# Mixing attention of a two-block fp32 network on one Trainium2 core: values as the stationary operand, two heads in two column halves; shared-key attention in pairs of heads; output laid by features

## The chip, the core and the metric

One core of one Trainium2 chip. The time is the device time of the whole program in microseconds (us), the median of three runs. TensorE multiplies (stationary operand loaded by LDWEIGHTS, the other one streamed), VectorE and ScalarE work on SBUF and PSUM, POOL is the fourth engine, SyncE (SP) issues most DMAs. Each engine runs its own list of instructions in order and waits on semaphores of the others.

## The reference, cut to what matters

The program is one long chain for 512 tokens of width 1024: a first block (gated delta rule, dilated attention, two feed-forward layers), then a second block of two layers. Each of these two layers has a mixing stage between its input and its output products; the change is in this stage alone.

```
qa, ka, va, zb, qc, kc, vc = split_cols(h @ w_in, IN_SIZES)     # 6 local heads, gate, 6 query / 2 key heads of 64
o_a = neighbourhood_attention(qa, ka, va, ka_x, va_x, rpb)       # local window + 256 context keys, one softmax
o_b = spatial_gating(gelu(zb), w_s, b_s, g_sgu)
o_c = gqa_latent(q_c, k_c, vc, kc_x, vc_x)                       # 512 + 256 keys, each key head serves 3 query heads
y = concat(rms_norm(o_a, g[:384]), rms_norm(o_b, g[384:640]), rms_norm(o_c, g[640:])) @ w_o
```

The first layer (l = 0) does the same for 256 context tokens, whose attention is over the 256 context keys alone.

## The kernel before

All heavy products of the program split fp32 operands into a rounded part and a rest (fp32r) and add three products; the attention of the mixing stage is in plain fp32, where one matmul is two passes in the trace.

The stage is a software pipeline over a list of steps that `mix_steps` (L3006) makes. A step holds one or two jobs; a job is one head and one tile of 128 queries. The list: for each of three pairs of local heads 4 local steps (two heads, 256 local and 256 context keys each) and, in the first layer, 2 context steps (two heads, 256 keys); then the shared-key part: in the first layer 6 steps of two heads for the context tokens, then for each of 4 query tiles 6 single steps, one head each, with 512 + 256 keys. That is 48 steps in the first layer and 36 in the second.

`pe_attention` (L1352) does at iteration n: side work, the scores of step n (L1364; two heads in the two halves of the rows), the turning of the exponentials of step n-2 by transposes against the identity (`tp`, L400, L403), and the values of step n-3 (`mm`, L390, L392): there the turned exponentials (128 keys x 128 queries) are stationary and 64 columns of V are streamed, so that the output has queries on the partitions. `dve_attention` (L1391) takes the maxima (L1403, or with the bias L1409), the negated maximum over both banks (L1414), copies what lies over 512 columns of a turned tile (L1424), adds the denominators (L1434), takes the reciprocal (L1436) and scales the output of each head (L1439). `act_attention` (L1445) copies turned tiles of step n-2, then does the Exp of step n. PSUM is a ring of eight banks taken in turn by `bank`; taking one waits for the reader of what it held.

Side work is hung on step numbers by `side_steps` (L3214): the spatial gating; the second layer's modulation in the first layer's stage (`pe_mod`, L1488, and its transposes; `mods_at(3, 12)`: half a unit at steps 12 and 13, 15 and 16, ...); behind the local heads `act_group` (L3100), which squares and adds the gated part and the local part, token by token, takes 1/rms, `dve_group` scales, `pe_back` (L3126, L3132) turns the tiles of 128 features back so that features lie on the partitions, and `act_back` copies them with the gain; `act_third`, `dve_third`, `pe_third`, `act_third_out` do the same for each finished query tile of the shared-key part. POOL and VectorE split the results into rounded part and rest for the output products (`pool_third`, L3194; `dve_third_low`, L3199; L453). The last query tile's share of this lies in the output stage, and `pool_norm_weights` (L988, with L1031) stands behind it on POOL. Side work precedes the rest of an iteration on each engine.

The start of the stage waits for the bias of the heads (POOL, L3051); TensorE fills that wait with 19 matmuls of no use (`pe_keep_busy`, L395, L398).

Of the kernel before, what the change touches and what calls it, by code (L numbers as in the profile page):

```python
# [8 lines left out]
F32 = mybir.dt.float32  # L9
# [143 lines left out]
class Ring:  # L153
# [7 lines left out]
    def begin(self):  # L161
        self.i, self.held, self.kept = 0, [None] * len(self.tiles), set()
# [8 lines left out]
    def take(self, *name):  # L171
        while self.i % len(self.tiles) in self.kept:
# [5 lines left out]
        return self.tiles[s], before  # L178

# [96 lines left out]

class Norm:
# [16 lines left out]
def build(nc, a, out):  # L294
    ctx = ExitStack()
    with ctx:
# [27 lines left out]
        banks = [ctx.enter_context(nc.psum_tensor(f"ps{i}", [128, 512], F32))[:, :] for i in range(8)]  # L324
# [49 lines left out]
        def bank(*name):  # L374
            ps, before = PS.take(*name)
            if before:
                pe.wait_ge(*at("ps", *before))
            return ps

# [957 lines left out]
        def attn_l(n, e):  # L1337
            return MIX["L"][n % 3][:, 512 * e:512 * e + 768 - 256 * e]

        def attn_p(n, e):  # L1340
            return MIX["P"][n % 2][:, 512 * e:512 * e + 768 - 256 * e]

        def mod_row(l):
            return MOD_ROW[l]

# [3 lines left out]
        def width(job):  # L1349
            return sum(w for _, w, _ in job[0])  # L1350

        def pe_attention(tag, steps_, side, ready):  # L1352
            for nm in ready:
                pe.wait_ge(*at(*nm))
            for n in range(len(steps_) + 3):
                side(n)
                if n < len(steps_):
                    for b in range(len(steps_[n][0][0])):
                        pss = [bank(tag, n, e, "score", b) for e in range(len(steps_[n]))]
                        parts = len(steps_[n][0][0][b][0])  # L1360
                        for i in range(parts):
                            for e, job in enumerate(steps_[n]):
                                q, k, off = job[0][b][0][i]
                                t = pe.e.matmul(pss[e][:, off:off + int(np.prod(k.shape[1:]))], q, k, start=True, stop=True)  # L1364
                                if i == parts - 1:
                                    t.then_inc(*pe.done("score", tag, n, e, b))
                if 0 <= n - 2 < len(steps_):
                    m = n - 2
                    for e, job in enumerate(steps_[m]):
                        nb = width(job) // 128  # L1370
                        for c in range(0, nb, 4):
                            k = min(4, nb - c)
                            ps = bank(tag, m, e, "turn", c)
                            if m == 0 and e == 0:
                                pe_keep_busy((tag, m, e, "turn", c), 19)
                            pe.wait_ge(*at("exp", tag, m, e))
                            tp([(ps[:, i * 128:(i + 1) * 128], attn_l(m, e)[:, (c + i) * 128:(c + i + 1) * 128])
                                for i in range(k)]).then_inc(*pe.done("turned", tag, m, e, c))
                    pe.mark("l read", tag, m)
                if n >= 3:  # L1380
                    m = n - 3
                    ps = bank(tag, m, "value")
                    for e, job in enumerate(steps_[m]):
                        vals = job[1]
                        for c in range(0, len(vals), 4):
                            pe.wait_ge(*at("p", tag, m, e, c))
                        t = mm(ps[:, 64 * e:64 * e + 64], [(attn_p(m, e)[:, i * 128:(i + 1) * 128], v)
                                                           for i, v in enumerate(vals)])
                    t.then_inc(*pe.done("value", tag, m))

        def dve_attention(tag, steps_, side):  # L1391
            for n in range(len(steps_) + 3):
                side(n)
                if n < len(steps_):
                    for e, (banks_, _, _, bias_ready) in enumerate(steps_[n]):
                        m = stats(n, e)
                        for b, (_, w, bias) in enumerate(banks_):
                            ps = PS.of(tag, n, e, "score", b)[:, 0:w]
                            dve.wait_ge(*at("score", tag, n, e, b))
                            if n >= 4:  # L1400
                                dve.wait_ge(*at("out", tag, n - 4))
                            if bias is None:
                                dve.e.reduce_max(m[:, b:b + 1], ps, AX).then_inc(*dve.done("max", tag, n, e, b))  # L1403
                                continue
                            if n >= 3:
                                dve.wait_ge(*at("l read", tag, n - 3))
                            dve.wait_ge(*at(*bias_ready))
                            halves = lambda z: z.rearrange("p (a b) -> p a b", a=2)
                            dve.e.tensor_tensor_reduce(halves(attn_l(n, e)[:, 0:w]), halves(ps), bias, 1.0, 0.0 - 3e38,  # L1409
                                                       A_, ALU.max, m[:, b:b + 1]).then_inc(  # L1410
                                *dve.done("ps", tag, n, e, "score", b))
                            dve.mark("max", tag, n, e, b)
                        dve.wait_ge(*at("max", tag, n, e, len(banks_) - 1))
                        dve.e.tensor_reduce(m[:, 3:4], m[:, 0:len(banks_)], AX, ALU.max, negate=True).then_inc(  # L1414
                            *dve.done("top", tag, n, e))
                if 0 <= n - 2 < len(steps_):
                    m = n - 2
                    for e, job in enumerate(steps_[m]):
                        nb = width(job) // 128
                        for c in range(4, nb, 4):  # L1420
                            dve.wait_ge(*at("turned", tag, m, e, c))
                            if m >= 2:
                                dve.wait_ge(*at("value", tag, m - 2))
                            dve.e.tensor_copy(attn_p(m, e)[:, c * 128:nb * 128],  # L1424
                                              PS.of(tag, m, e, "turn", c)[:, 0:(nb - c) * 128]).then_inc(
                                *dve.done("ps", tag, m, e, "turn", c))
                            dve.mark("p", tag, m, e, c)
                if n >= 3:
                    j = n - 3
                    for e, (banks_, _, o, _) in enumerate(steps_[j]):  # L1430
                        m = stats(j, e)
                        dve.wait_ge(*at("exp", tag, j, e))
                        if len(banks_) > 1:
                            dve.e.reduce_sum(m[:, 4:5], m[:, 4:4 + len(banks_)], AX).then_inc(*dve.done("den", tag, j, e))  # L1434
                            dve.wait_ge(*at("den", tag, j, e))
                        dve.e.reciprocal(m[:, 3:4], m[:, 4:5]).then_inc(*dve.done("rden", tag, j, e))  # L1436
                        dve.wait_ge(*at("rden", tag, j, e))
                        dve.wait_ge(*at("value", tag, j))
                        dve.e.tensor_scalar(o, PS.of(tag, j, "value")[:, 64 * e:64 * e + 64], m[:, 3:4], None, M).then_inc(  # L1439
                            *dve.done("out", tag, j, e))  # L1440
                    dve.mark("ps", tag, j, "value")
                    dve.mark("out", tag, j)
                dve.mark("step", tag, n)

        def act_attention(tag, steps_, side):  # L1445
            for n in range(len(steps_) + 3):
                side(n)
                if 0 <= n - 2 < len(steps_):
                    m = n - 2
                    for e, job in enumerate(steps_[m]):  # L1450
                        k = min(4, width(job) // 128)
                        act.wait_ge(*at("turned", tag, m, e, 0))
                        if m >= 2:
                            act.wait_ge(*at("value", tag, m - 2))
# [3 lines left out]
                if n < len(steps_):  # L1458
                    if n >= 3:
                        act.wait_ge(*at("l read", tag, n - 3))  # L1460
# [2336 lines left out]
```

## Time and profile before

| what | value |
|---|---|
| median of 3 runs | 3434.24 us (3433.84 to 3436.61) |
| the profiled execution's own time | 3435.35 us |
| its span, first to last instruction | 3433.5 us |
| TensorE busy | 3340.9 us, 97% |
| VectorE, ScalarE, POOL busy | 1622.6, 1169.9, 332.8 us |
| mean granted TensorE clock | 0.992 |
| instructions | 43010 |

The profiled execution is 1.1 us above the median. Busy time says how much of the span an engine works; where TensorE is busy without a gap, only its own work counts. TensorE's records overlap, since they contain the flow through the array: the pace is read from one start to the next. The granted clock is given as a share of 2.4 GHz; 0.5 is the lower level, 1.2 GHz.

### The profile page before, as it was taken

How to read it: one execution, taken by the hardware profiler on the slowest of the kernel's cores; microseconds unless marked ns; L12 is line 12 of the kernel's file. 1: busy time of each engine (PE TensorE's matmuls, PEld its weight loads, DVE VectorE, ACT ScalarE, POOL GpSimd, SP SyncE). 2: the span in 40 equal slices, each digit the busy share in tenths (PEclk: the TensorE clock that was granted, in tenths of full speed). 3: DMA queues.
4: the chain of work that ended last, by engine and by line, in shares of the span. 5: the costliest groups of instructions: out<-in, count | busy, mean ns of one | idle time of the engine just before them, and what ended most of it. 6: DMA issues, size and time to landing. Idle time of an engine off the chain costs nothing.

```text
span 3433.5 us, 43010 instructions
## 1 busy us (share of the span) xinstructions
PE 3340.9 (97%) x18154; PEld 2757.9 (80%) x18154; DVE 1622.6 (47%) x2778; ACT 1169.9 (34%) x2014; POOL 332.8 (10%) x566
## 2 busy tenths in 40 slices
PE   7999999999999999999999999999999999999999
PEld 5887978887888878887887677888887787777886
DVE  5747544444543554354237645433444426544444
ACT  6547332222443522222236533211112336432212
POOL 1101000000210010001000014100001301021000
PEclk9999999999999999999999999999999999999999
DMA  3102032232226323222224421222111222012421
GB/s 134 50 25 74 1 98 74 94 127 86 77 75 232 135 101 108 74 74 84 74 73 158 166 74 49 74 74 74 43 32 68 47 62 84 25 50 86 136 74 37
DMA packets 190545, 282.02 MB, mean 82 GB/s; under 512 B 18952, under 2 KB 121864, under 8 KB 190224
## 3 DMA queue, kind: packets, MB, share of 16 engines
q1 hardware_dynamic: 188176, 272.19, 23.6%
q10 hardware_dynamic: 2176, 7.08, 0.6%
q8 instruction: 143, 2.34, 0.3%
q14 instruction: 50, 0.41, 0.0%
HBM read 274.01 MB, written 2.10 MB: 80 GB/s over the span
## 4 chain that ended last, share of the span: by engine, by line
PE 89%; ACT 4%; DVE 3%; POOL 2%; issue 1%; DMA 1%; ACTq 0%; DVEq 0%; POOLq 0%; SPq 0%
PE ps L789 10%; PE ps L791 10%; PE ps L790 10%; PE ps L507 6%; PE ps L508 6%; PE ps L509 6%; PE ps L820 5%; PE ps L821 5%; PE ps L822 5%; PE ps L403 4%; PE ps L392 3%; PE ps L1364 3%; PE ps L582 2%; PE ps L583 2%; PE ps L584 2%; ACT U L412 1%
## 5 line engine op out<-in xcount | busy, mean ns | idle before, releaser
L412 ACT ACTIVATE R<-ring 128x2048 fp32r<-128x2048 f32 (+4 forms) x285 | 401.7, 1421 | 1005.0 <-PE ps L791 352.1
L789 PE MATMUL ps<-R,R 128*128 128x512 f32 (+1 forms) x1760 | 651.6, 370 | 8.5 <-DVE R L1277 3.8
L790 PE MATMUL ps<-R,R 128*128 128x512 f32 (+1 forms) x1760 | 648.9, 369 | 0.0
L791 PE MATMUL ps<-R,R 128*128 128x512 f32 (+1 forms) x1760 | 648.8, 369 | 0.0
L507 PE MATMUL ps<-R,R 128*128 128x512 f32 (+1 forms) x1016 | 399.3, 393 | 19.5 <-DVE ringlo L603 10.6
L789 PEld LDWEIGHTS ps<-R,R 128*128 128x128 f32 x1760 | 332.5, 189 | 69.7 <-DVE R L1277 4.5
L508 PE MATMUL ps<-R,R 128*128 128x512 f32 (+1 forms) x1016 | 382.7, 377 | 0.0
L509 PE MATMUL ps<-R,ringlo 128*128 128x512 f32 (+1 forms) x1016 | 382.0, 376 | 0.0
L791 PEld LDWEIGHTS ps<-R,R 128*128 128x128 f32 x1760 | 332.4, 189 | 55.6
L790 PEld LDWEIGHTS ps<-R,R 128*128 128x128 f32 x1760 | 332.5, 189 | 54.6
L725 DVE TENSOR_TENSOR R<-ring,R 128x2048 fp32r<-128x2048 f32 x88 | 203.8, 2317 | 304.4 <-ACT R L412 304.3
L820 PE MATMUL ps<-R,R 128*128 128x512 f32 (+1 forms) x880 | 327.9, 373 | 0.9 <-DVE X L3527 0.9
L603 DVE TENSOR_TENSOR ringlo<-ring,R 128x1024 fp32r<-128x1024 f32 (+3 forms) x153 | 176.6, 1163 | 315.5 <-ACT R L412 315.4
L821 PE MATMUL ps<-R,R 128*128 128x512 f32 (+1 forms) x880 | 324.6, 369 | 0.0
L822 PE MATMUL ps<-R,R 128*128 128x512 f32 (+1 forms) x880 | 324.4, 369 | 0.0
L412 ACT ACTIVATE U<-ps 128x512 f32<-128x512 f32 (+4 forms) x332 | 174.4, 544 | 364.1 <-PE ps L403 216.8
L851 DVE TENSOR_TENSOR U<-SQ,ps 128x512 f32<-128x512 f32 (+1 forms) x110 | 69.5, 632 | 405.8 <-PE ps L791 380.2
L507 PEld LDWEIGHTS ps<-R,R 128*128 128x128 f32 x1016 | 195.2, 192 | 75.5 <-issue 14.8
L508 PEld LDWEIGHTS ps<-R,R 128*128 128x128 f32 x1016 | 195.5, 192 | 35.8 <-issue 4.6
L509 PEld LDWEIGHTS ps<-R,ringlo 128*128 128x128 f32 x1016 | 195.0, 192 | 35.5
L864 POOL CAST R<-U 128x512 fp32r<-128x512 f32 (+1 forms) x110 | 63.1, 573 | 1428.6 <-DVE U L851 1428.6
L820 PEld LDWEIGHTS ps<-R,R 128*128 128x128 f32 x880 | 166.3, 189 | 36.4 <-issue 7.6
(285 smaller groups left out, 4822.4 us busy)
## 6 DMA issues: line engine op xcount, KB each, us to landing
ring<-in_w_mod SPq DMA_DIRECT2D x24, 2048.0 KB, 8.1
ring<-in_ffn_w_in SPq DMA_DIRECT2D x44, 1024.0 KB, 12.1
ring<-in_w_ffn_in SPq DMA_DIRECT2D x44, 1024.0 KB, 12.3
ring<-in_ffn_w_out SPq DMA_DIRECT2D x10, 2048.0 KB, 7.9
ring<-in_w_ffn_out SPq DMA_DIRECT2D x10, 2048.0 KB, 8.3
ring<-in_dil_w_in SPq DMA_DIRECT2D x9, 2048.0 KB, 7.8
ring<-in_gdn_w_in SPq DMA_DIRECT2D x8, 2048.0 KB, 8.8
ring<-in_w_o SPq DMA_DIRECT2D x6, 2048.0 KB, 8.3
```

The costliest lines, as they stand in the source:

```text
L412: return act.e.activation(o, i, fn, **kw)
L507: pe.e.matmul(ps[:, 0:x.n], hi[:, k, :], x.hi[k], start=(k == 0), stop=False)
L508: pe.e.matmul(ps[:, 0:x.n], hi[:, k, :], x.lo[k], start=False, stop=False)
L509: return pe.e.matmul(ps[:, 0:x.n], lo[:, k, :], x.hi[k], start=False, stop=(k == p.kt - 1))
L603: dve.e.tensor_tensor(p.pick(ring_lo[i]), p.pick(ring[i]), hi, SUB).then_inc(*dve.done("w lo", p.tag, p.n))
L725: dve.e.tensor_tensor(WI[p][1], ffn_in_half(tag, c, p, ring), WI[p][0], SUB).then_inc(*dve.done("wi lo", tag, c, p))
L789: pe.e.matmul(ps, w[0], x[0], start=(k == 0), stop=False)
L790: pe.e.matmul(ps, w[0], x[1], start=False, stop=False)
L791: t = pe.e.matmul(ps, w[1], x[0], start=False, stop=(k == 7))
L820: pe.e.matmul(ps[:, 0:n], w[0], x[0], start=(k == 0), stop=False)
L821: pe.e.matmul(ps[:, 0:n], w[0], x[1], start=False, stop=False)
L822: t = pe.e.matmul(ps[:, 0:n], w[1], x[0], start=False, stop=(k == 1))
```

## The change

A step is now always two jobs (`Step`, `Job`). What changes:

- Values (`pe_values`): V (128 keys x 64) is stationary, the turned exponentials (128 columns of queries) are streamed; head 0 writes partitions 0 to 63 of one bank, head 1 partitions 64 to 127, their matmuls in turn. The output has features on the partitions and queries in columns, in `RAW`. Since the reciprocal of the denominator then belongs to a column, two more matmuls spread it (the reciprocals as stationary operand, repeated over 64 columns, against the identity); VectorE copies that row and multiplies (`dve_out`).
- Shared-key steps of the latents: two heads at once (one of each key head), 768 keys each, 12 steps for 24 in each layer. The scores lie in three neighbouring banks (0 to 2 or 3 to 5 in turn); head 0 has its 512 keys first, head 1 its 256 context keys. They are computed in two halves, each with 512 columns of one head beside 256 of the other; all else takes banks 6 and 7 in turn (`PS.limit(6, 7)`). In such an iteration the order on TensorE is: first turned chunk, scores half 0, second chunk, values, scores half 1, side work, third chunk.
- One maximum, one Exp (768 wide) and one accumulated denominator for each head; the maxima of both heads are negated by one instruction ("top"), for which both Exps wait. The Exp of step n-1 is done in ScalarE's iteration n (before: of step n).
- Norms of the local and shared-key parts by features: ScalarE squares, TensorE adds over the partitions with a matrix of ones in fp32 (`pe_local_sum`, `pe_third_sum`), ScalarE takes Ln and Exp of a whole tile, VectorE multiplies with gain and 1/rms. The transposes back remain for the gated part only (2 of 5). The squares of the local part stand on ScalarE in one block with those of the gated part, at the iteration behind the local heads.
- Modulation units start at step 3 (`mods_at(3, 3)`); `w_o` and the gain are read in the order of the new layout, `w_o` in three DMAs for one.

```diff
-                        t = mm(ps[:, 64 * e:64 * e + 64], [(attn_p(m, e)[:, i * 128:(i + 1) * 128], v)
-                                                           for i, v in enumerate(vals)])
+        def pe_values(tag, m):
+            jobs, P = step_jobs(tag, m), attn_p(tag, m)
+            ps = bank(tag, m, "value")
...
+            for i in range(n):
+                for e, job in enumerate(jobs):
+                    o = job.w * e + 128 * i
+                    pe.e.matmul(ps[64 * e:64 * e + 64, 0:128], job.values[i], P[:, o:o + 128], start=(i == 0),
+                                stop=(i == n - 1))
+            pe.wait_ge(*at("rden", tag, m))
+            for e in range(2):
+                t = pe.e.matmul(ps[64 * e:64 * e + 64, 128:256], stats(m, e)[:, 3:4].broadcast_to([128, 64]), ident,
+                                start=True, stop=True)
```

```diff
+                    if n == first_wide(tag):
+                        PS.limit(6, 7)
+                    for c in chunks[:1]:
+                        pe_turned(tag, n - 2, c)
+                    if n < n_steps:
+                        pe_wide_scores(tag, n, 0)
+                    for c in chunks[1:2]:
+                        pe_turned(tag, n - 2, c)
+                    pe_values(tag, n - 3)
+                    if n < n_steps:
+                        pe_wide_scores(tag, n, 1)
+                    side(n)
+                    for c in chunks[2:]:
+                        pe_turned(tag, n - 2, c)
```

```diff
                 if n == n1:
-                    act_group(l, 1, at("step", tag, n - 1))
-                if n == n1 + 1:
-                    act_group(l, 2, at("step", tag, n - 1))
+                    act_gated_norm(l, at("step", tag, n - 1))
+                    for s in range(2 - l):
+                        act_local_squares(l, s, at("step", tag, n - 1))
...
-        MODS_0, MODS_1 = mods_at(1), mods_at(3, 12)
+        MODS_0, MODS_1 = mods_at(1), mods_at(3, 3)
```

How the order of instructions moves. On TensorE, in the middle of the second layer's shared-key part, two single steps before (L1364 scores, L403 turns, L392 values) and one pair after (L1413 scores, L434 turns, L1445 values, L1449 the reciprocals):

```order
11253 L1364 MATMUL ps<-U 128x512
11254 L1364 MATMUL ps<-U 128x256
11255 L403 MATMUL ps<-KC,U 128x128 x6
11256 L392 MATMUL ps<-U 128x64 x6
11257 L1364 MATMUL ps<-U 128x512
11258 L1364 MATMUL ps<-U 128x256
11259 L403 MATMUL ps<-KC,U 128x128 x6
11260 L392 MATMUL ps<-U 128x64 x6
```
```order
11263 L434 MATMUL ps<-KC,U 128x128 x8
11264 L1413 MATMUL ps<-U 128x512
11265 L1413 MATMUL ps<-U 128x256
11266 L434 MATMUL ps<-KC,U 128x128 x4
11267 L1445 MATMUL ps<-U 64x128 x12
11268 L1449 MATMUL ps<-KC,U 64x128 x2
11269 L1413 MATMUL ps<-U 128x512
11270 L1413 MATMUL ps<-U 128x256
```

The scores of a head stood together; those of a pair are now in two halves, with the second turned chunk and the values of an earlier step between them, and the third chunk of one step is followed at once by the first of the next (x8).

On ScalarE in the second layer, behind the local heads, before (squares of 256 and of 384 columns, with Exps and a copy between) and after:

```order
1108 L412 ACTIVATE U<-ps 128x512
1109 L412 ACTIVATE U<-ps,U 128x512
1110 L412 ACTIVATE U<-ps,U 128x256
1111 L412 ACTIVATE U<-U 128x384 x4
1112 L412 ACTIVATE U<-U,KC 128x4
1113 L412 ACTIVATE U<-U 128x4
1114 L412 ACTIVATE U<-ps 128x512
```
```order
1054 L443 ACTIVATE U<-ps,U 128x768 x2
1055 L443 ACTIVATE U<-ps 128x512
1056 L443 ACTIVATE U<-U 128x256 x4
1057 L443 ACTIVATE U<-U,KC 128x4
1058 L443 ACTIVATE U<-U 128x4
1059 L443 ACTIVATE U<-U 128x512 x3
1060 L443 ACTIVATE U<-ps 128x512
1061 L443 ACTIVATE U<-ps,U 128x768 x2
```

The squares of 256 columns (gated part) and now those of the local part (U from U, 512 columns, x3) form one block, and the copy of the first turned chunk (row 1060) stands behind it.

On VectorE at the start of a stage (ISA is the addition of the bias with the maximum, and its accumulator's read), before and after:

```order
953 L1409 ISA U<-ps,U 128x512
954 L1409 ISA U 128x1
955 L1414 TENSOR_REDUCE U<-U 128x1
956 L1409 ISA U<-ps,U 128x512
957 L1409 ISA U 128x1
958 L1414 TENSOR_REDUCE U<-U 128x1
```
```order
953 L1505 ISA U<-ps,U 128x512
954 L1505 ISA U 128x1
955 L1505 ISA U<-ps,U 128x512
956 L1505 ISA U 128x1
957 L1509 TENSOR_SCALAR U<-U 128x2
```

The negated maximum, for which the Exp waits, came after each head and now comes once, after both.

## Rows read from the trace of the kernel before

**Rows 1.** The page: busy time of the engines; shares of the chain that ended last.
```profile
PE 3340.9 (97%) x18154; PEld 2757.9 (80%) x18154; DVE 1622.6 (47%) x2778; ACT 1169.9 (34%) x2014; POOL 332.8 (10%) x566
...
PE 89%; ACT 4%; DVE 3%; POOL 2%; issue 1%; DMA 1%; ACTq 0%; DVEq 0%; POOLq 0%; SPq 0%
```

**Rows 2.** Stretches, both mixing stages: busy PE, PEld, DVE, ACT, POOL (records), clock, DMA.
```profile
1778.00:1985.00 207.00, 201.49 (x1477) 149.04 (x1478) 137.10 (x500) 117.66 (x350) 18.73 (x21) 0.99 0.41 144
2826.00:2972.00 146.00, 143.86 (x1013) 116.17 (x1014) 95.73 (x341) 89.84 (x249) 15.75 (x15) 1.00 0.18 60
```

**Rows 3.** Timeline of TensorE, a local step (start, length, line; xrecords).
```profile
2844.23 1.14 PE L1364 MATMUL ps<-U 64*128 64x256 f32 x8
2845.30 1.09 PE L403 MATMUL ps<-KC,U 128*128 128x128 f32 x8
2846.22 1.90 PE L392 MATMUL ps<-U 128*128 128x64 f32 x16
2848.05 1.14 PE L1364 MATMUL ps<-U 64*128 64x256 f32 x8
```

**Rows 4.** Timeline of TensorE, a single shared-key step.
```profile
2950.44 1.55 PE L1364 MATMUL ps<-U 64*128 64x512 f32 x4
2951.92 0.88 PE L403 MATMUL ps<-KC,U 128*128 128x128 f32 x6
2952.63 1.45 PE L392 MATMUL ps<-U 128*128 128x64 f32 x12
2954.01 1.55 PE L1364 MATMUL ps<-U 64*128 64x512 f32 x4
```

**Rows 5.** Timeline of TensorE, values of a step with two value tiles.
```profile
1853.22 1.00 PE L392 MATMUL ps<-U 128*128 128x64 f32 x8
1854.15 0.70 PE L1364 MATMUL ps<-U 64*128 64x256 f32 x4
```

**Rows 6.** Timeline of TensorE, a modulation row (four column groups of 32) and the next.
```profile
1820.16 1.92 PE L1488 MATMUL ps<-ring,SCT 128*32 128x512 f32 x16
1822.02 1.13 PE L1364 MATMUL ps<-U 64*128 64x256 f32 x8
```

**Rows 7.** TensorE behind the local heads, first layer; then that stretch with its clock.
```profile
1861.94 0.89 PE L403 MATMUL ps<-KC,U 128*128 128x128 f32 x4 [0.67 <-ACT U L412]
...
1867.70 0.44 PE L403 MATMUL ps<-KC,U 128*128 128x128 f32 x2 [3.03 <-ACT U L412]
...
1869.32 3.43 PE L1488 MATMUL ps<-ring,SCT 128*32 128x512 f32 x16
1872.68 1.55 PE L1364 MATMUL ps<-U 64*128 64x512 f32 x4
...
1868.00:1873.00 5.00, 4.99 (x27) 1.94 (x26) 2.60 (x12) 1.74 (x8) 0.00 (x0) 0.66 0.01 3
```

**Rows 8.** ScalarE, first layer: first of six gated squares; first row behind them.
```profile
1857.10 0.42 ACT L412 ACTIVATE U<-U 128x256 f32<-128x256 f32 x1 [0.26 <-DVE U L1439]
...
1860.79 0.64 ACT L412 ACTIVATE U<-ps 128x256 f32<-128x256 f32 x2
```

**Rows 9.** Start of the first stage: ScalarE's, VectorE's and TensorE's rows.
```profile
1784.03 1.28 ACT L408 ACT_TABLE_LOAD   x1 [6.15 <-DVE U L1414]
1785.33 0.72 ACT L412 ACTIVATE U<-U 128x512 f32<-128x512 f32 x1
...
1785.61 0.15 DVE L1414 TENSOR_REDUCE U<-U 128x1 f32<-128x1 f32 x1
...
1786.19 1.36 PE L403 MATMUL ps<-KC,U 128*128 128x128 f32 x8 [0.87 <-ACT U L412]
```

**Rows 10.** One single step: VectorE's maxima (512 and 256 columns), ScalarE's copy.
```profile
2951.60 1.02 DVE L1403 TENSOR_REDUCE U<-ps 128x1 f32<-128x512 f32 x2 [0.69 <-PE ps L1364]
...
2952.61 0.60 ACT L412 ACTIVATE U<-ps 128x512 f32<-128x512 f32 x1 [1.85 <-PE ps L403]
```

**Rows 11.** TensorE at the first stage's end; its wait in the output stage.
```profile
1979.39 1.55 PE L392 MATMUL ps<-U 128*128 128x64 f32 x12 [0.42 <-ACT U L412]
...
1998.08 0.41 PE L1089 MATMUL ps<-U 128*32 128x256 f32 x2 [4.16 <-POOL R L1031]
```

**Rows 12.** Loads of one modulation row, by source line: least, median, most ns; first, last start.
```profile
L1488 PEld LDWEIGHTS ps<-ring,SCT x16: 106/110/110, 1820.2 to 1821.1; 128*32 128x32 f32 x16
```

More of the change, by code:

```diff
@@ L171, in take @@
     def take(self, *name):
-        while self.i % len(self.tiles) in self.kept:
+        while self.i % len(self.tiles) in self.kept or self.only and self.i % len(self.tiles) not in self.only:
             self.i += 1
@@ L178, in take, with take_at @@
         return self.tiles[s], before
+    def take_at(self, slots, *name):
+        before = [self.held[s] for s in slots]
+        for s in slots:
+            self.held[s] = name
+        self.slot[name] = slots[0]
+        return before
     def of(self, *name):
@@ L1353, in pe_attention @@
+        def pe_attention(tag, side, ready):
+            n_steps = len(MIX[tag])
             for nm in ready:
                 pe.wait_ge(*at(*nm))
-            for n in range(len(steps_) + 3):
-                side(n)
[L1357 to L1386, printed above, removed]
-                        t = mm(ps[:, 64 * e:64 * e + 64], [(attn_p(m, e)[:, i * 128:(i + 1) * 128], v)
-                                                           for i, v in enumerate(vals)])
-                    t.then_inc(*pe.done("value", tag, m))
@@ L1391, in dve_attention @@
-        def dve_attention(tag, steps_, side):
-            for n in range(len(steps_) + 3):
-                side(n)
[L1394 to L1443, printed above, removed]
@@ new lines, in pe_local_sum, with act_local_rstd, dve_local @@
+        def pe_local_sum(l, s):
+            ps = bank("local", l, s)
+            for k in range(3):
+                pe.wait_ge(*at("local square", l, s, k))
+                t = pe.e.matmul(ps[:, 0:NS2[s]], ones, MGv[s][2][:, k, :], start=(k == 0), stop=(k == 2))
+            t.then_inc(*pe.done("sum", "local", l, s))
+        def act_local_rstd(l, s):
+            act_rstd(NS2[s], 1.0 / 384, e1, "local", l, s)
+        def dve_local(l, s, k):
+            dve.wait_ge(*at("rstd", "local", l, s))
+            dve.e.scalar_tensor_tensor(MGv[s][2][:, k, :], RAW[s][:, k, :], col(C_GOUT + 8 * l + k),
+                                       RR.of("local", l, s)[:, 0:NS2[s]], M, M).then_inc(*dve.done("merged", l, s, k))
+            if k == 2:
+                dve.mark("rr read", "local", l, s)
@@ new lines, in pe_third_sum, with act_third_rstd, dve_third @@
+        def pe_third_sum(l, i):
+            ps = bank("third", l, i)
+            pe.wait_ge(*at("square", "third", l, i))
+            for j in range(3):
+                t = pe.e.matmul(ps[:, 0:128], ones, hs4(SQ.of("third", l, i), j), start=(j == 0), stop=(j == 2))
+            t.then_inc(*pe.done("sq read", "third", l, i))
+            pe.mark("sum", "third", l, i)
+        def act_third_rstd(l, i):
+            act_rstd(128, 1.0 / 384, e1, "third", l, i)
+        def dve_third(l, i):
+            s, c = third_place(l, i)
+            dve.wait_ge(*at("rstd", "third", l, i))
+            for j in range(5, 8):
+                dve.e.scalar_tensor_tensor(MGv[s][2][:, j, c], RAW[s][:, j, c], col(C_GOUT + 8 * l + j),
+                                           RR.of("third", l, i)[:, 0:128], M, M).then_inc(
+                    *dve.done("third merged", l, i, j))
+            dve.mark("rr read", "third", l, i)
+            dve.mark("third merged", l, i)
@@ L3201, in dve_third_low @@
[L3201 removed]
+                *dve.done("third lo", l, i))
+            if c.stop == NS2[s]:
                 for k in range(5, 8):
```

491 lines of the change are left out of this document (309 added, 182 removed).

## Prediction

> **What bounds the kernel now.** I read the page first: TensorE is busy 97% of the span and 89% of the chain of waits is its own work; VectorE and ScalarE are busy for half and a third of it [rows 1]. So a change pays by what it takes off TensorE, and costs where it makes TensorE wait. Then the table by stretches for the two mixing stages, which alone are touched: 201.5 of 207 us and 143.9 of 146 us busy [rows 2]. The stages are 353 of 3433.5 us, 10%; everything else should keep its time. Then the timeline of TensorE, read by start times, since its records overlap. A local step of two heads takes 3.82 us: 1.07 scores, 0.92 turns (8 transposes), 1.83 values (8 products, 16 records, since an fp32 product is two passes) [rows 3]. A shared-key step of one head takes 3.57: 1.48 scores, 0.71 turns, 1.38 values [rows 4]. One follows the other without a gap.
>
> **Prices out of these rows.** Two transposes more cost 0.21 (0.92 against 0.71), so a pass of 128 columns takes 0.107 to 0.109, with 0.06 to start [rows 3, 4]. A pass of 64 columns, as in the values now, comes every 0.112 (0.45 for 4 records more), hardly less: a half-wide product pays the load of 128 weight columns. A pass of 512 columns takes 0.43: the modulation row has 16 of them in 1.86 us, four at a time in four column groups [rows 6], so column groups do overlap here. Row halves too: a local step's scores are 8 passes of 256 (0.213 each, 1.71 one by one) in 1.07 [rows 3]. The shared-key scores are 1.28 of streaming in 1.48 [rows 4]: 0.20 is the change into row halves and out of them with its refill. I take 0.20 for each entry into row halves, 0.15 for each entry into columns or the full array.
>
> The Trainium skill (TensorEngine Tiling, Key Properties) says that a change of tiling mode drains the engine. That speaks against this change, which has one more such change in a local step and five, where two single steps had four, in a pair. The trace agrees that it costs. Without the 60 added changes (24 local, 12 small, 24 pairs) at 0.15 the sum below would be 9 us better, -44; with them it is -35, and I keep them.
>
> **The change, part by part.**
> - Local steps, 24. Values become 4 key tiles and one reciprocal row for each half, 2 passes each: 10 pairs of passes at 0.109, and 0.18 for the column mode: 1.27 for 1.83. 24 x 0.56 = 13.4 off.
> - Small steps (context, 12 in the first layer). Values take 0.93 now [rows 5]; then 6 x 0.109 + 0.18 = 0.83. 1.2 off.
> - Shared-key pairs, 24 for 48 single steps. Scores in two halves of 512 beside 256 columns: 2 x 0.853; 12 transposes 1.31; 14 pairs of value passes 1.53; five changes of mode 0.85; together 5.40 for 7.14. 24 x 1.74 = 41.8 off.
> - Norms by features: transposes go (30 for the local heads, 30 for the shared-key ones, 60 x 0.109 = 6.5) and fp32 sums with ones come: 6 of 512 and 3 of 256 columns (6.4), 30 of 128 columns (6.5). 6.3 on.
> - First layer, behind the local heads: now ScalarE squares and TensorE waits 0.67 and 3.03 us [rows 7]; behind it the granted clock is 0.66 in a 5 us stretch, near the lower level of 1.2 GHz for part of it, and the modulation takes 3.36 for 1.86: 2.0 more. Afterwards ScalarE does one block of 3.7 (six gated squares [rows 8]) and 6 squares of 512 and 256 columns, some 2.5; TensorE has a modulation, a step and the first sums to do meanwhile. I leave 1.0 of wait: 4.7 off.
> - Second layer, the same block of ScalarE (four gated squares 2.6, three of 512 columns 1.5) now stands in step 15, inside the pairs, ahead of the copy of the first turned tile. It starts when VectorE has ended step 14, whose two maxima run until some 1.7 us into TensorE's next step; the values need that copy, since with banks 6 and 7 alone they take the same bank. They start at 6.5 and not at 2.1: 4.4 of wait, and a clock fall like that of [rows 7], 2.0. 6.4 on.
> - Start of a stage: the first Exp waits for both heads' tops, and its table load stands behind that wait. The load began at 1784.03 upon the first top; the second top ended at 1785.76 [rows 9]. TensorE's wait of 0.87 grows by 1.85, in both layers, and 2.7 is near the wait of 3.03 that lost the clock: 1.0 each for that. 5.7 on.
> - Modulations in pairs, 5: its copy on VectorE stands ahead of the tops and holds one of two banks: 0.4 each, 2.0 on (between 0 and a copy and its latency, 0.9).
> - End of a stage: weight splits (1.04) and a square stand ahead of the copies on ScalarE, where now waits of 0.42 are seen [rows 11]: 2.2 more each. In the first layer POOL's weights for the norm, behind the last shared-key tile, hold TensorE for 4.16 us [rows 11]; sum, Ln, Exp and three products by columns replace a product and turns: 1.1 later. 5.5 on.
> - At nothing: the modulations moved from step 12 to 3 (their 1.86 us are unchanged and the ring of three slots gives each load nine steps); w_o read in three pieces (hidden behind a whole stage); VectorE's smaller tops. The cover is that VectorE needs some 3.1 us in a pair (two maxima of 768 columns near 1.0 each, a copy, a row, a product), ScalarE 3.4 (two Exp of 768 near 1.1, two copies of 0.60) [rows 9, 10], under 5.40.
>
> Sum: -13.4 - 1.2 - 41.8 + 6.3 - 4.7 + 6.4 + 5.7 + 2.0 + 5.5 = -35.2. The profiled execution took 3435.35 us, 1.1 above the median of the three runs; 3400.2 there, 3399 beside the median.
>
> Bounds: values between full overlap at 0.107 (2 us less) and the rivals below; and the added waits (second layer's block, starts, modulations, ends: 19.6) between a third of that (13 less) and twice it (20 more).
>
> **Rivals.**
> 1. *The halves do not overlap.* Two column halves run one after the other. For it: no row of before has halves of 64 columns. Against: four groups of 32 overlap fully [rows 6]. Price: 24 x 10 + 12 x 6 + 24 x 14 = 648 passes of 0.109, 71 us: 3470, slower. It decides from half of the passes in line. Chance 0.04.
> 2. *The loads are not hidden.* A value pass pays its own load, as the 64-column passes do now (0.112 for 0.054 of streaming): 0.056 on each of 648: 36 us, 3435, no change. Against: in the modulation the last loads start at 1821.1, under matmuls that still stream [rows 12]. Chance 0.05. The Trainium skill (TensorE: Matmul & The Clock Gate, Part 3, The mechanism) says that a load overlaps a running matmul only where the row groups differ; column halves share theirs, so by it this rival would hold. The trace of the modulation, whose groups also share rows, disagrees.
> 3. *The two banks bind.* In each pair one copy of 512 columns with its semaphores shows, 0.60 and 0.2 [rows 10]: 24 x 0.8 = 19: 3418, still faster. For it: four users of two banks in each step, and an order with VectorE's side work ahead of the tops. Against: the sums above leave 2 us a step. Chance 0.15. The Trainium skill (TensorEngine Tiling, PSUM Bottleneck) warns of just this.
> 4. *The waits stay as now*: no clock lost at the starts, the block in the second layer covered: 12 to 14 us less, 3386. Chance 0.08.
>
> **How the numbers follow.** The forecast has 0.68, its own spread 3390 to 3410. The range 3383 to 3421 takes in rivals 3 and 4 and leaves out 1 and 2 and tails. What a measurement can tell from no change is 0.2%, 7 us. Faster: 0.68 + 0.15 + 0.08 = 0.91; same 0.05 (rival 2); slower 0.04 (rival 1).
>
> **What would show it.** In the profile after: value records of the two halves starting within some 10 ns of each other, a local step of 3.26 us and a pair of 5.4 between scores; a wait of TensorE for ScalarE of 4 to 5 us in the second layer some three steps into the pairs; none of 3 us in the first layer at that place; waits near 2.7 before the first turns; stages of about 184 and 132 us for 207 and 146. I am wrong if value records come singly, or if waits for banks stand in each pair, or if anything outside the two stages moves by over 2 us.

## The result, and the profile after

The changed kernel takes 3426.01 us (median of 11 runs, 3422.16 to 3430.79), the kernel before 3435.63 beside it (11 runs, 3430.06 to 3438.83): a ratio of 0.9973, 95% interval 0.9965 to 0.998. It is faster, by 9.6 us and not by the 35 of the forecast; 3426 lies above the range. The profiled execution has a span of 3425.2 us for 3433.5.

The table by stretches, for the two mixing stages from their first scores to the first output product (columns as in [rows 2]):

```profile
1777.03:1981.63 204.60, 185.36 (x1629) 117.92 (x1629) 123.53 (x353) 104.47 (x262) 21.21 (x22) 0.97 0.43 145
2823.41:2962.38 138.97, 124.82 (x1111) 86.99 (x1111) 83.23 (x223) 78.54 (x181) 17.55 (x15) 0.96 0.23 63
```

The stages are 2.1 and 6.6 us shorter (206.7 and 145.6 before), everything outside them together 0.4 longer. TensorE's busy time fell by 16 and 19 us, but it now stands still for 19 and 14 us where it stood for 5 and 2, and its clock is 0.97 and 0.96.

TensorE's timeline, a local step and a pair of shared-key heads:

```profile
1945.28 1.12 PE L1413 MATMUL ps<-U 64*128 64x512 f32 x4
1946.34 1.09 PE L434 MATMUL ps<-KC,U 128*128 128x128 f32 x8
1947.36 1.12 PE L1413 MATMUL ps<-U 64*128 64x512 f32 x4
1948.41 0.66 PE L434 MATMUL ps<-KC,U 128*128 128x128 f32 x4
1949.00 1.53 PE L1445 MATMUL ps<-U 128*64 128x128 f32 x24
1950.36 0.39 PE L1449 MATMUL ps<-KC,U 128*64 128x128 f32 x4
...
2844.69 1.13 PE L1423 MATMUL ps<-U 64*128 64x256 f32 x8
2845.76 1.09 PE L434 MATMUL ps<-KC,U 128*128 128x128 f32 x8
2846.78 1.09 PE L1445 MATMUL ps<-U 128*64 128x128 f32 x16
2847.71 0.39 PE L1449 MATMUL ps<-KC,U 128*64 128x128 f32 x4
2848.02 1.14 PE L1423 MATMUL ps<-U 64*128 64x256 f32 x8
```

The prices held. 24 value records of a pair take 1.36 us from start to start, two passes per 0.113: the column halves overlap. The first passes of the two halves start 7 ns apart (2846.782 and 2846.789), and so do their loads; a load record of the pair lasts 0.137, so that 24 in line would take 3.3 us by themselves. A pair takes 5.4 (forecast 5.40), the values of a local step 1.24 for 1.83 in [rows 3] (forecast 1.27), the whole step 3.33 (forecast 3.26), as its turns take 1.02 and not 0.92.

The same view at the waits (in brackets: the wait, and what ended it):

```profile
1787.66 1.97 PE L434 MATMUL ps<-KC,U 128*128 128x128 f32 x8 [3.34 <-ACT U L443]
1789.56 3.64 PE L1606 MATMUL ps<-ring,SCT 128*32 128x512 f32 x16
...
1803.36 0.66 PE L434 MATMUL ps<-KC,U 128*128 128x128 f32 x4 [1.06 <-ACT U L443]
...
1873.20 1.12 PE L1445 MATMUL ps<-U 128*64 128x128 f32 x8 [4.39 <-ACT U L443]
1874.11 0.64 PE L1449 MATMUL ps<-KC,U 128*64 128x128 f32 x4
1874.68 6.19 PE L3266 MATMUL ps<-U,KC 128*128 128x512 f32 x12
...
1889.73 1.09 PE L1413 MATMUL ps<-U 64*128 64x512 f32 x4 [1.97 <-ACT U L443]
...
2834.32 1.82 PE L434 MATMUL ps<-KC,U 128*128 128x128 f32 x8 [3.61 <-ACT U L443]
...
2879.90 1.09 PE L1445 MATMUL ps<-U 128*64 128x128 f32 x16 [2.40 <-ACT U L443]
...
2894.45 2.83 PE L1445 MATMUL ps<-U 128*64 128x128 f32 x24 [4.11 <-ACT U L443]
```

Nearly every wait ends with ScalarE. Its timeline at the first start and at the block of squares behind the first layer's local heads:

```profile
1785.50 1.28 ACT L439 ACT_TABLE_LOAD   x1 [8.62 <-DVE U L1509]
1786.79 0.72 ACT L443 ACTIVATE U<-U 128x512 f32<-128x512 f32 x1
...
1866.44 0.42 ACT L443 ACTIVATE U<-U 128x256 f32<-128x256 f32 x1 [0.87 <-DVE U L1554]
...
1870.01 2.68 ACT L443 ACTIVATE U<-U 128x6 f32<-128x6 f32 x7
1872.60 0.45 ACT L443 ACTIVATE U<-ps,U 128x256 f32<-128x256 f32 x1
```

The block lasts from 1866.44 to 1872.60, 6.2 us. Behind it stand two Exps, and TensorE's values begin at 1873.20, just behind the first: they take the bank that this Exp reads. Eight banks are taken in turn, and the values' bank was last given, eight takings before, to the scores of head 0 one step earlier, since the modulation's row took one in between. The wait is that of a bank, not of the sums. And the granted clock (last but two) behind the four long waits:

```profile
1786.00:1790.00 4.00, 2.34 (x12) 1.77 (x16) 3.86 (x15) 3.96 (x11) 1.22 (x1) 0.58 0.65 244
1790.00:1793.00 3.00, 3.00 (x16) 0.40 (x8) 0.03 (x1) 2.51 (x8) 0.00 (x0) 0.50 0.00 0
...
1873.00:1881.00 8.00, 7.80 (x27) 4.58 (x28) 2.15 (x8) 1.99 (x9) 0.00 (x0) 0.64 0.23 88
2834.00:2838.00 4.00, 3.68 (x16) 2.41 (x16) 2.59 (x10) 3.97 (x13) 0.00 (x0) 0.57 0.01 2
2892.00:2899.00 7.00, 4.55 (x32) 3.36 (x32) 0.58 (x2) 4.13 (x10) 0.00 (x0) 0.54 0.00 0
```

At 0.50, the lower level of 1.2 GHz, a modulation row takes 3.57 us from start to start for 1.86.

### The profile page after: what moved, and what is told of

The parts are those of the page before. It is cut to its first block, busy times and chain, and to the rows that moved or that the text cites. A ratio compares the mean times of both kernels' runs of the same rounds, so it can differ in the third digit from the quotient of the medians.

```text
span 3425.2 us, 43033 instructions
## 1 busy us (share of the span) xinstructions
PE 3307.6 (97%) x18412; PEld 2699.4 (79%) x18412; DVE 1598.4 (47%) x2522; ACT 1143.2 (33%) x1850; POOL 336.8 (10%) x567
## 4 chain that ended last, share of the span: by engine, by line
PE 88%; ACT 4%; DVE 3%; POOL 2%; issue 1%; DMA 1%; ACTq 0%; DVEq 0%; POOLq 0%; SPq 0%
PE ps L820 10%; PE ps L821 10%; PE ps L822 10%; PE ps L538 6%; PE ps L539 6%; PE ps L540 6%; PE ps L851 5%; PE ps L853 5%; PE ps L852 5%; PE ps L434 4%; PE ps L613 2%; PE ps L615 2%; PE ps L614 2%; PE ps L1445 2%; ACT U L443 2%; PE ps L1413 1%
## 5 line engine op out<-in xcount | busy, mean ns | idle before, releaser
L538 PEld LDWEIGHTS ps<-R,R 128*128 128x128 f32 x1016 | 195.4, 192 | 77.1 <-issue 16.3
## 6 DMA issues: line engine op xcount, KB each, us to landing
ring<-in_ffn_w_in SPq DMA_DIRECT2D x44, 1024.0 KB, 12.1
```

What stands on the lines that cost most here:

```text
L538: pe.e.matmul(ps[:, 0:x.n], hi[:, k, :], x.hi[k], start=(k == 0), stop=False)
```

## The experiments

All edits are to the changed kernel. None leaves a part of the computation out. Each was timed beside the kernel before, to which each ratio refers; the changed kernel's own is 0.9973. The theory to test: TensorE's pieces are as forecast, and what is missing are waits that the order on ScalarE and VectorE makes, and the clock behind them. The rivals: the overlap is not where the gain comes from; two banks bind; the slow passages have another cause. The kernel before itself took 3433.8 to 3436.5 beside these experiments, so they are best compared by their ratios. A profile shows one execution of each: outside the two stages, whose work none of these edits changes, e1 to e7 take 3077 to 3087 us in it (the changed kernel 3081.6), and I give the stages apart where it matters.

**e1, table ahead.** `act_log_table()` before the loop of `act_attention`.

> The changed kernel, but ScalarE loads the table for Exp at the start of the mixing stage, before it waits for the first two tops. In the changed kernel TensorE waits 3.34 and 3.61 us for the first Exp of the two stages, with the table load of 1.28 behind that wait, and the clock is near half for some 4 us behind it, which costs 2.8 and 1.8. Theory (the load on the path makes the wait long enough to lose the clock): waits of 2.1 and 2.3, clock kept or lost for less, 3 to 7 us less than the changed kernel, 3419 to 3423. Rival (the load was beside something else, the second top alone sets the start): waits unchanged, 3426. Second rival: a wait of 2.1 loses the clock as well: 2.6 less, 3423.

3424.04 us, 0.997 (0.9961 to 0.998): no gain that can be told from the changed kernel's. The start waits did shrink, to 2.20 and 2.93, the clock stayed at 1.00 there, and the first stage is 4 us shorter. But in the second layer the clock was 0.53 over 11 us behind the wait of 2.41, and 0.54 over 15 us around the block. In this execution (3429.1, 5 above the median) the first stage gained 4.0 us and the second lost 7.5. The mechanism at the start held; the gain was given back at other waits here, and how much of it in the other executions isn't known.

**e2, Exps ahead.**

```diff
-                side(n)
                 chunks = ...
+                early = chunks[:1] if len(chunks) == 3 else chunks if n == first_wide(tag) + 1 else []
+                for c in early:
+                    act_copied(tag, n - 2, c)
                 if 1 <= n <= n_steps:
                     act_exp(tag, n - 1)
...
+                side(n)
                 behind_exp(n)
```

> The changed kernel, but on ScalarE the Exps of a step and the copy of the first turned chunk stand ahead of the side work of the iteration (gating, the block of squares), and where the first pair follows the last narrow step the copies stand ahead of the Exps. Theory (the waits that the forecast lacked come from side work ahead of the Exps and copies that TensorE waits for): the three waits of 1.06 at context steps go, 1.97 and the ones of 0.89 and 0.56 at the first layer's change to pairs go for the most part, 2.40 at the second layer's; the 4.39 and 4.11 at the block of squares fall to some 2.5 and 1.5, and where they no longer lower the clock 2.9 and 2.4 come back: 10 to 19 us less than the changed kernel, 3407 to 3416. Rival (the waits come from VectorE's tops or from banks, whatever ScalarE's order): the waits stay within 4 us in sum, 3422 or more.

3417.72, 0.995 (0.9938 to 0.9962), 8 us below the changed kernel, a little short of the range. The 1.06s and the 2.40 are gone, 1.97 fell to 0.98, the 4.11 became 1.0 and the clock is 1.00 from 2876 to 2900. The first layer's block still costs 4.16, now ahead of the sums (L3267 there), with its fall of the clock. Two things got worse: the last sums of the shared-key part wait 1.80 in each stage, where 1.19 was seen before the values, and the starts waited 3.43 and 4.68 in this execution. Even so the stages are 6.2 and 6.9 us shorter, 13 together and inside the range; the rest of the program took 5 us longer in this execution, for which I have no cause.

**e3, squares spread.** A gated square in the iteration behind its gating.

```diff
-                    act_gated_norm(l, at("step", tag, n - 1))
+                if n - 1 in gate and gate[n - 1][1] == 2:
+                    act_gated_square(l, gate[n - 1][0], at("step", tag, n - 1))
+                if n == n1:
+                    act_gated_norm(l)
```

> The changed kernel, but each gated square (0.52 us with its accumulator's read) is done on ScalarE in the iteration behind its tile's gating, so that the block behind the local heads keeps the squares by features alone (first layer 6.2 us to 3.0, second 4.2 to 2.1). Theory (the length of this block sets the waits of 4.39 and 4.11, and those the clock behind them): waits of 1.2 and 2.0, clock kept, 3.2 + 2.9 and 2.1 + 2.4, less 0 to 2 us for the ten squares beside the local steps: 8 to 10 less than the changed kernel, 3416 to 3418. Rival (TensorE waits for what stands behind the block, tops or banks): less than 3 us gained, 3423 or more.

3419.46, 0.9952 (0.9939 to 0.9965). The waits at the blocks are 0.91, and 1.69 and 1.52 in two pieces, the clock is 1.00 behind both; the context steps wait 1.46 for 1.06. 7 us for 8 to 10: the length of the block set these waits. The execution profiled is the slowest of six (3426.7; the others 3414 to 3423), so its waits are read here and not its time.

**e4, waits filled.** Matmuls of no use in the four long waits.

> The changed kernel, but TensorE's four long waits are filled with matmuls of ones against the identity whose result is overwritten: 13 more ahead of the first turns of each stage (3.1 us for 3.34 and 3.61), 17 ahead of the turns before the 4.39 (4.0), 16 ahead of the values before the 4.11 (3.8). No wait gets shorter. Theory (the slow passages behind the four waits are the clock, lost because TensorE stood still): clock 1.00 there, 9 to 10 us less than the changed kernel, 3416 to 3417, about half of what the forecast missed in the waits. Rival (the passages are slow for another reason, such as the transfers that run then): time unchanged or up by 1, 3426 to 3427.

3419.42, 0.9956 (0.9944 to 0.9968), though TensorE does 59 more matmuls. The two stages take 200.9 and 136.9 us for 204.6 and 139.0. So the slow passages are the clock, lost where TensorE stood still. 6 us and not 9 to 10, as it fell behind two shorter waits, 1.98 at 1880.93 and 2.41 at 2871.05 (0.72 over 6 us at each), which had lowered nothing in the changed kernel (1.00).

**e5, one by one.** The loop over heads outside, over key tiles inside.

> The changed kernel, but in the values of a step all matmuls of head 0 (partitions 0 to 63) come first and then all of head 1 (64 to 127); the number of matmuls and their results are the same. Theory (the gain in the values comes from the overlap of the two column halves, in turn): value passes run one after the other, a local step's values take 16 x 0.109 = 1.75 for 0.93, a pair's 24 x 0.109 = 2.6 for 1.36; in all 24 x 8 + 12 x 4 + 24 x 12 = 528 passes of 0.109 less the overlap that is lost, 50 to 57 us more than the changed kernel, 3475 to 3483. Rival (the engine overlaps them whatever the order, or the gain comes from the 128 columns streamed behind each load): under 10 us more.

3464.71, 1.0089 (1.0074 to 1.0105): 39 us more than the changed kernel by the medians. The overlap is where the values' gain comes from. In the profiled execution (3454.1, the fastest of four by 10 us) the two stages are 14.3 and 16.3 us longer, so that 31 of the 39 are seen. The size is smaller than expected, as part of the overlap survives:

```profile
2872.00 1.25 PE L1445 MATMUL ps<-U 128*64 128x128 f32 x13
...
2873.42 0.38 PE L1449 MATMUL ps<-KC,U 128*64 128x128 f32 x2
2873.73 1.13 PE L1423 MATMUL ps<-U 64*128 64x256 f32 x8
```

From the first value to the next scores a local step takes 1.73 for 1.24; 16 value passes one by one (1.75) and the rows of the reciprocals (0.31) would be 2.06. The second head's first pass starts at 2872.49, with the first head's fifth. A pair's values and rows take 2.44 for 1.67; 24 x (0.49 + 0.77) = 30 us.

**e6, tops apart.** With e1, in step 0 each head's top is negated and awaited alone.

> The changed kernel with the Exp table loaded ahead (as in e1), and in the first step of a stage the negated maximum is made for each head behind its own sum with the bias, and each Exp waits for its own. Theory (start wait = table + second head's bias, 1.65 us later than the first's): TensorE waits some 0.5 before the first turned chunk and 1.1 before the second, in place of 3.34 and 3.61, no clock fall at either start: 8 to 9 us less than the changed kernel, 3417 to 3418. Rival, by what e1 showed (the falls of the clock that are spared at the starts come at the next waits, 2.41 and the block of squares, in part of the executions): the waits shrink as said, 4 us less, 3421 to 3423.

3429.63, 0.9985 (0.9976 to 0.9993): more than the changed kernel, and the theory's time is refuted. In the first layer the start waits are 0.86 and 0.34 for 3.34; in the second 1.34, but then 1.97 for the next step's top. The clock is 1.00 at both, but 0.57 over 12 us from 2877 and 0.51 over 14 us from 2895. The next two take this apart.

**e10, e6 with the copies ahead at the change to pairs.** Of e2's edit the early copies alone; ScalarE's side work stays ahead of them and of the Exps.

> As e6 (table ahead, tops apart in the first step), and at the first iteration after the first pair's scores ScalarE copies the turned chunks of the last narrow step ahead of the first wide Exps. In e1 and e6 the fall of the clock at the second layer's start was spared, and one of 10 us stood at the wait of 2.41 there, with one of 14 at the block behind it, against 6.8 in the changed kernel. Theory (the wait of 2.41 is what lowers the clock there): wait and its fall are gone, the block's fall is 7 us, 2.4 + 5 + 3 less than e6: 3418 to 3421. Rival (the long falls come with anything that spares the start, and not from this wait): 2.4 less than e6, 3426 to 3428.

3416.68, 0.9953 (0.9941 to 0.9966), 11 to 13 us below e6, more than expected. Clock 1.00 from 2874 to 2884, 0.79 from 2884 to 2892. So the fall behind the wait of 2.41 goes with that wait.

**e11, starts filled.** `pe_keep_busy(..., 32)` for 19.

> The changed kernel with 13 more matmuls of no use ahead of the first turns of each stage alone; nothing else moves, no wait behind them is shorter. Theory A (each fall stands by itself): the two falls at the starts are gone, 4 to 5 us less than the changed kernel, 3421 to 3422. Theory B (what e1 and e6 showed: with the start spared the clock falls for longer at the waits of 2.41 and 4.11 of the second layer): gain at the starts 4 to 5, loss of 5 to 9 there, 3425 to 3430.

3430.9, 0.9987 (0.9979 to 0.9996), 0.9 above the range of theory B; theory A is out. Nothing behind the starts was touched, and 5 us were lost. The profiled execution is a faster one, 3426.4. TensorE from the wait of 2.41 on, and the clock there:

```profile
2874.41 1.38 PE L1445 MATMUL ps<-U 128*64 128x128 f32 x16 [2.41 <-ACT U L443]
2875.57 0.65 PE L1449 MATMUL ps<-KC,U 128*64 128x128 f32 x4
2876.15 2.07 PE L1413 MATMUL ps<-U 64*128 64x512 f32 x4
2878.15 1.97 PE L3216 MATMUL ps<-U 128*128 128x64 f32 x8
```
```profile
2874.00:2885.00 11.00, 10.59 (x54) 6.60 (x56) 3.93 (x10) 3.32 (x7) 0.00 (x0) 0.55 0.00 1
```

In the changed kernel the same wait, at 2879.90, lowered nothing: the scores behind its values take 1.06 us there and 2.00 here.

**e7, in order.** e1, e2, e3 and e6 together; on VectorE, among the pairs, side work other than the modulation's behind the tops.

> All at once, without filling: table ahead and tops apart in the first step (e6), Exps and the copies that TensorE waits for ahead of ScalarE's side work (e2), gated squares spread (e3), and on VectorE, among the pairs, the tops ahead of all side work but the modulation's. The pieces of TensorE's work are the changed kernel's. Theory (all that the forecast missed is waits that the order of ScalarE and VectorE makes, and the clock behind them): waits in the stages of 17 and 12 us fall to 5 and 3, no fall of the clock inside the stages: 25 to 31 less than the changed kernel, 3395 to 3401, where the forecast of 3399 was. Rival (TensorE's own pieces were forecast too short as well, or shorter waits still lower the clock): 3404 to 3412.

3407.45, 0.9922 (0.9908 to 0.9935): the rival's range. The second stage is clean behind its start, where waits of 1.56 and 0.99 still cost some clock (0.76 from 2825 to 2832). In the first a wait of 3.72 is new, with ScalarE's row that ended it and the clock behind:

```profile
1883.40 1.12 PE L434 MATMUL ps<-KC,U 128*128 128x128 f32 x4 [3.72 <-ACT RR L443]
```
```profile
1882.98 0.37 ACT L443 ACTIVATE RR<-ps,KC 128x128 f32<-128x128 f32 x1 [7.76 <-DVE U L3292]
```
```profile
1882.00:1899.00 17.00, 15.24 (x61) 8.46 (x62) 10.30 (x25) 6.57 (x14) 4.60 (x5) 0.51 0.29 110
```

The 1/rms of the third waits for VectorE to scale the local heads (L3292), which I had put behind the tops, and TensorE needs the bank that it reads.

**e8, tops first.** The scaling ahead of the tops again, the modulation's copy behind them.

> As e7, but on VectorE, among the pairs, the tops stand ahead of the copy of the modulation's row too, while the scaling of the local heads keeps its place ahead of them. In e7 that scaling stood behind the tops, and these behind the modulation's copy, so that ScalarE's 1/rms waited 7.76 us, TensorE 3.72 at the third iteration of the pairs, and 17 us of half clock followed in the first layer. Theory (this one misplaced piece is what kept e7 from 3399): the 3.72 is gone, no long fall in the first layer, 3.7 + 7 less than e7, 3395 to 3398. Rival (a fall of the clock comes at another place instead): 3401 to 3405.

3401.36, 0.9909 (0.9896 to 0.9923). The same TensorE instructions as in the changed kernel, in the profiled execution at full clock in both stages:

```profile
1773.77:1963.42 189.65, 179.27 (x1629) 115.57 (x1629) 122.78 (x354) 103.98 (x262) 20.79 (x22) 1.00 0.47 156
2805.91:2932.73 126.82, 120.81 (x1111) 84.51 (x1111) 82.89 (x224) 79.15 (x181) 16.57 (x15) 1.00 0.25 70
```

The stages are 15.0 and 12.1 us shorter than in the changed kernel. The median lies in the rival's range, the profiled execution's own 3397.27, the fastest of five, in the theory's: its stages came as said. Where the others, up to 3405, lost their time isn't known; their clock over the whole span is 0.990 to 0.993 for 0.993. One wait is new, three times; TensorE's row, and VectorE's:

```profile
1901.40 0.65 PE L434 MATMUL ps<-KC,U 128*128 128x128 f32 x4 [1.07 <-DVE MOD L1643]
```
```profile
1899.37 1.82 DVE L1496 TENSOR_REDUCE U<-ps 128x1 f32<-128x768 f32 x2 [0.44 <-PE ps L1413]
1901.11 0.16 DVE L1548 RECIPROCAL U<-U 128x2 f32<-128x2 f32 x1
1901.18 0.17 DVE L1643 TENSOR_REDUCE MOD<-ps 128x8 f32<-128x32 f32 x1
```

**e9, e8 with the starts filled.** Two more matmuls of no use in the first layer, six in the second.

> As e8, and the start waits are filled: 2 more matmuls of no use in the first layer, 6 more in the second, where e7 waited 1.56 and 0.99 us and the clock fell for 3.4 us. Theory (that fall comes from the start wait): 1 to 2 us less than e8. Rival: the same, or a fall elsewhere.

3401.86, 0.9906 (0.9892 to 0.9919): the same. e8 had no fall at the starts, so there was none to spare.

**e12, turn first.** In e8 the read of the modulation's turned row ahead of the tops.

> As e8, but in the iterations among the pairs that turn a modulation's row, VectorE reads that turn ahead of the tops (the copy of the row itself stays behind them). In e8 the read stood behind two maxima of 1.82 us, held one of the two banks, and TensorE waited 1.07 us before the next turns, three times. Theory (the two banks are enough as long as no long work of VectorE stands ahead of the one that frees a bank): the three waits fall to 0.25 or less, 2.5 less than e8 in the first layer's stage, 3398 to 3400. Rival (VectorE then holds up the tops, and the Exps and turns behind them): no gain, 3401 to 3403.

3397.41, 0.9885 (0.9869 to 0.9902; 4 runs, 3395.91 to 3399.15): 4 us below e8 by the medians, 39 below the kernel before. That it is faster than e8 isn't shown: the intervals of the two ratios overlap, and in the profiled executions of which e12's is its slowest and e8's its fastest, the stages take 189.3 and 127.6 us for 189.7 and 126.8. The three waits are gone; one of 1.61 is new, once, with a clock of 0.83 over the 10 us around it. This version beats both kernels and reaches the time that the forecast gave to the change.

## Why the prediction was wrong

By its own terms, for the profiled executions. Waits are the gaps over 0.1 us in TensorE's timeline in the two stages (5.4 and 2.1 before, 19.2 and 14.1 after). Work is the rest of each stage. The clock's part of it is the difference to e8, whose TensorE does the same at 1.00 (179.3 and 121.0), less the 2.0 lost before behind [rows 7].

| term | forecast | measured |
|---|---|---|
| TensorE's own pieces (13.4 + 1.2 + 41.8 off, 6.3 on) | -50.1 | (179.3 + 121.0) - (199.3 + 143.5) = -42.5 |
| waits in the stages | +11.8 | 33.3 - 7.5 = +25.8 |
| clock | +2.0 | (185.4 - 179.3) + (124.9 - 121.0) - 2.0 = +8.0 |
| outside the stages | +1.1 | +0.4 |
| sum | -35.2 | -8.3 |

- **The overlap and its price: right**, in the trace and in e5. Rivals 1 and 2 are out: 24 records in 1.36 us leave no room for passes or loads in line. The Trainium skill (TensorE: Matmul & The Clock Gate, Part 3, The mechanism) says that a load overlaps a running matmul only where row groups differ. The trace doesn't agree for column halves, which share their rows: with 24 loads of 0.056 in line, the price of rival 2, beside 12 x 0.109 of streaming this would have been some 2.6 us (an estimate), and it is 1.36.
- **Changes of mode: priced too low.** A group of transposes between row halves and column halves takes 0.59 and 1.02, where between row halves and the full array it took 0.50 and 0.92, and a third's sum takes 0.86 where six passes were costed at 0.65. In a local step I charged 0.18 for the column halves and 0.25 shows (0.10 in the turns, 0.15 in the values); in the small steps the turns' share and in the sums all of it was left out. The Trainium skill (TensorEngine Tiling, Key Properties) has a drain of TensorE at each change of mode; the trace agrees. With 24 local steps at 0.07, 12 small steps at 0.06 (2.02 for 2.06, not 1.96) and 8 sums at 0.21 that is 4.1 of the 7.6 missing here; the other 3.5 I haven't itemised.
- **The block in the first layer: the listed term that failed most.** "I leave 1.0 of wait: 4.7 off." The block was 6.2 long, as summed, but the wait was 4.39, and the clock was lost again (3.3 for 2.0 before): 2.0 on and not 4.7 off. I counted what TensorE had to do, not what it needed: its values wanted the bank of an Exp that stood behind the block. In the second layer the same question was asked of the copy, and 4.4 was forecast for 4.11.
- **Waits that weren't in the list: the largest part of the miss, put at nothing.** Three times 1.06 at context steps, 0.59 + 1.97 + 0.67 + 0.89 + 0.56 at the first layer's change to pairs, 0.53 + 2.40 at the second's, 11 us together. Most have one cause, a part of the change that I read and did not cost: the Exp of a step is done an iteration later, behind that iteration's side work, or with copies behind it. e2, which turns that order round, takes away 8 of the 11; 0.98, 0.59, 0.67 (this one on VectorE) and 0.56 stay.
- **The starts:** 3.34 and 3.61 for 2.7 and 2.9, clock lost for 2.8 (turns, modulation row and scores 1.90 + 3.57 + 1.23 for 1.02 + 1.86 + 1.07) and 1.8, and not 1.0 each.
- **Modulations in pairs, ends, second layer's block: near.** 0.2 for 0.4 each; 2.0 and 1.5 for 2.2 each; 4.1 for 4.4. Rival 3 was wrong for the steady pairs, at 5.4, and right for a misplaced piece (e7, e8). Rival 4's conditions were nearly made in e8 and e12, and they stand at 3401 and 3397, not at 3386: the pieces are dearer, and waits that it didn't list are left.
- **The range** allowed for twice the added waits, 20 us more. Those came near their forecast, some 20.6 us with their clock for 19.6 (starts 9.6, second layer's block 6.2, modulations 0.9, ends 3.9). What lay outside it was what the range didn't vary: the first layer's block (6.7 us), the unlisted waits (11) and TensorE's pieces (7.6). These make 26 of the 27 us missed.

## What to carry to other kernels

Where a change moves an instruction to a later iteration, walk each of its readers once with the side work now in front of it, and ask of every bank which engine frees it and behind what. A per-step sum finds none of that. On a TensorE that is otherwise full, price the clock behind a wait too: the four long waits here, 15.5 us, lost 10 us more behind them. And don't judge a repair alone: those of the starts by themselves (e1, e6, e11) gained nothing that can be told or lost, those behind them (e2, e3) gained 8 and 7, and all together 25 (e8).

## What was not expected of the hardware

- **The loads of column halves are hidden as well.** Halves of 64 columns that share all rows take 0.113 us for two passes with their loads (24 records in 1.36), though each load record lasts 0.137.
- **A spared fall of the clock can come back longer.** The wait of 2.4 us in the second layer cost no clock in the changed kernel. It was followed by 11 or 12 us at 0.53 to 0.57 in e1, e6 and e11, where the start waits were shortened or filled. In e3 and e5, whose second start kept its wait (4.19 and 4.09), the same wait of 2.4 cost none. e10 shows that it takes this wait, e11 that filling the starts alone brings it. Why the same wait lowers the clock in one kernel and not in another isn't settled.
- **Column halves overlap in part even when they don't alternate:** 1.73 us for 20 passes, of which 8 for one head, then 8 for the other (e5), for 1.24 in turn and 2.06 without overlap.
